# Attention score products of two maps issued alternately, in one Trainium2 layer kernel

### What does this kernel compute?

```
def block(args):
    q_blk, i = args                       # 128 queries
    s = jnp.einsum('bhmqd,bhmkd->bhmqk', q_blk, kt, preferred_element_type=jnp.float32)
    s = jnp.where(mask, s, NEG_INF)       # causal
    p = jax.nn.softmax(s, axis=-1)
    a = p[:, :, 0] - lam * p[:, :, 1]
    return jnp.einsum('bhqk,bhkv->bhqv', a.astype(vt.dtype), vt)
```

### What was edited?

The scores of a unit are now issued by one call: for each bank's width of columns the matmul of map 0 and then that of map 1, and after them the two mask matmuls, each of which reports its map as ready. The call waits for the exponential that frees the second of its two buffers. In the loop over units the calls were score map 0 of u+2, transposes of group 0, score map 1 of u+2, transposes of group 1, values of u-1. They are now transposes of all groups of u, scores of u+2, values of u-1.

```diff
-            def scores(u, m):
-
-                (t, hd), w = UNITS[u], 2 * u + m
+            def scores(u):
+
+                t, hd = UNITS[u]
                 n = P * (t + 1)
-                if w >= 3:
-                    pe.wait_ge(exp_done, w - 2)
-                half = slice(DH * m, DH * m + DH)
+                if u:
+                    pe.wait_ge(exp_done, 2 * u - 1)
                 for c0 in range(0, n, BANK):
                     c1 = min(n, c0 + BANK)
-                    pe.matmul(PS[w % 3][:, c0:c1], qT[half, hd, P * t:P * t + P], kT[half, hd, c0:c1],
-                              start=True, stop=(c1 < n))
-                pe.matmul(PS[w % 3][:, n - P:n], identb[:, :], causal[:, :], start=False, stop=True)\
-                    .then_inc(s_ready, 1)
+                    for m in range(2):
+                        half = slice(DH * m, DH * m + DH)
+                        pe.matmul(PS[(2 * u + m) % 3][:, c0:c1], qT[half, hd, P * t:P * t + P], kT[half, hd, c0:c1],
+                                  start=True, stop=(c1 < n))
+                for m in range(2):
+                    pe.matmul(PS[(2 * u + m) % 3][:, n - P:n], identb[:, :], causal[:, :], start=False, stop=True)\
+                        .then_inc(s_ready, 1)
...
             for u in range(2):
-                for m in range(2):
-                    scores(u, m)
+                scores(u)
...
-                for group in range(2):
-                    if u + 2 < H * T:
-                        scores(u + 2, group)
-                    if group <= UNITS[u][0] // 4:
-                        turn_weights(u, group)
+                for group in range(UNITS[u][0] // 4 + 1):
+                    turn_weights(u, group)
+                if u + 2 < H * T:
+                    scores(u + 2)
                 if u:
                     values(u - 1)
```

### Where does the old version spend its time?

One profiled execution on the slowest core, in us unless ns is written; L12 is line 12 of the kernel. 1 busy time (PEld: TensorE's weight loads), 2 busy tenths in 40 slices (PEclk: granted clock), 3 DMA queues, 4 the chain that ended last, 5 costly groups with the idle time before them and its releaser, 6 DMA issues.

```text
span 1342.0 us, 15278 instructions
## 1 busy us (share of the span) xinstructions
PE 1164.7 (87%) x5248; PEld 912.2 (68%) x5249; DVE 853.9 (64%) x819; ACT 686.6 (51%) x829; POOL 409.3 (30%) x454
## 2 busy tenths in 40 slices
PE   5999999999999899913999898998998998999970
PEld 4888888645656688812777776777777777777750
DVE  5322166655567332274778786887887887887856
ACT  5222211343466312130767776687787777777640
POOL 4056089622157300160112221232232321312210
PEclk9999999955799699955999998999999999999995
DMA  8111110300000310140898998999999988989839
GB/s 284 59 48 47 50 29 1 126 0 0 1 1 1 126 47 32 66 169 26 316 330 313 355 333 298 333 362 347 365 348 347 357 326 314 355 296 325 322 137 375
DMA packets 117257, 267.33 MB, mean 199 GB/s; under 512 B 15073, under 2 KB 15713, under 8 KB 117217
## 3 DMA queue, kind: packets, MB, share of 16 engines
q1 hardware_dynamic: 106272, 245.82, 50.3%
q0 software_dynamic: 9792, 16.80, 3.5%
q10 hardware_dynamic: 1152, 4.19, 0.8%
HBM read 259.96 MB, written 25.69 MB: 213 GB/s over the span
## 4 chain that ended last, share of the span: by engine, by line
PE 76%; DVE 9%; issue 5%; DMA 4%; POOL 3%; ACT 3%; POOLq 0%; DVEq 0%; SPq 0%; ACTq 0%
PE ps L1373 10%; PE ps L1246 10%; PE ps L1248 10%; PE ps L1247 10%; PE ps L1221 7%; PE ps L1147 6%; PE ps L1378 4%; PE ps L1157 4%; PE ps L1159 4%; PE ps L1158 4%; PE ps L1241 3%; DMA ew_raw<-in_expert_w_down 2%; DVE hid L1114 2%; ACT actT_hi L596 1%; POOL rp L492 1%
## 5 line engine op out<-in xcount | busy, mean ns | idle before, releaser
L1097 DVE TENSOR_TENSOR ew_lo<-ew_raw,ew_hi 128x2048 fp32r<-128x2048 f32 x193 | 433.6, 2288 | 79.6 <-ACT ew_hi L596 79.6
L596 ACT ACTIVATE ew_hi<-ew_raw 128x2048 fp32r<-128x2048 f32 x198 | 369.2, 1916 | 61.7 <-DMA ew_raw<-in_expert_w_down 58.4
L1246 PE MATMUL ps<-ew_hi,xT_hi 128*128 128x512 f32 x528 | 206.7, 392 | 2.5 <-DVE xT_lo L1102 2.5
L1248 PE MATMUL ps<-ew_hi,xT_lo 128*128 128x512 f32 x528 | 206.5, 391 | 0.0
L1247 PE MATMUL ps<-ew_lo,xT_hi 128*128 128x512 f32 x528 | 206.4, 391 | 0.0
L574 POOL DMA_INDIRECT expert_rows<-y,idx x33 | 64.2, 1944 | 243.0 <-DVE y L1122 243.0
L1157 PE MATMUL ps<-w_hi,hn_lo 128*128 128x512 f32 x320 | 125.7, 393 | 1.2 <-DVE w_lo L815 1.2
L1159 PE MATMUL ps<-w_hi,hn_hi 128*128 128x512 f32 x320 | 125.1, 391 | 0.0
L1158 PE MATMUL ps<-w_lo,hn_hi 128*128 128x512 f32 x320 | 125.1, 391 | 0.0
L1373 PE MATMUL ps<-ew_hi,actT_hi 128*128 128x512 f32 x264 | 112.8, 427 | 10.0 <-ACT actT_hi L596 10.0
L1246 PEld LDWEIGHTS ps<-ew_hi,xT_hi 128*128 128x128 f32 x528 | 99.7, 189 | 23.6 <-issue 2.9
(11 more groups left out here) (235 smaller groups left out, 1966.3 us busy)
## 6 DMA issues: line engine op xcount, KB each, us to landing
ew_raw<-in_expert_w_gate SPq DMA_DIRECT2D x66, 1024.0 KB, 8.1
ew_raw<-in_expert_w_up SPq DMA_DIRECT2D x66, 1024.0 KB, 9.1
ew_raw<-in_expert_w_down SPq DMA_DIRECT2D x66, 1024.0 KB, 6.4
w_raw<-in_w_in SPq DMA_DIRECT2D x40, 256.0 KB, 2.7
yin<-expert_rows SPq DMA_DIRECT2D x8, 1024.0 KB, 12.0
xin<-in_x SPq DMA_DIRECT2D x8, 512.0 KB, 8.1
wo_raw<-in_w_out SPq DMA_DIRECT2D x1, 4096.0 KB, 12.8
h<-in_x SPq DMA_DIRECT2D x8, 512.0 KB, 6.7
```

The costliest lines, as they stand in the source:

```text
L596: return nc.scalar.activation(dst, src, ACT.Copy)
L1097: dve.tensor_tensor(ew_lo[:, c, :], ew_raw[:, c, :], ew_hi[:, c, :].bitcast(F32), ALU.subtract)\
L1246: pe.matmul(dst, hi, w_hi, start=first, stop=False)
L1248: return pe.matmul(dst, lo, w_hi, start=False, stop=last)
```

### What were the times without the change?

| | |
|---|---|
| time, median of three runs | 1343.95 us (1342.76 to 1346.14) |
| span of the profiled execution | 1342.0 us |
| attention stage in that span | about 266 to 450 us |
| TensorE busy, whole span | 1164.7 us (87%) |
| L1221, score matmuls | 192 records, 103.4 us, mean 656 ns |

### What was predicted before the run?

TensorE was taken to bound the attention stage. To the 1343 us of before, 52 us for the now serial loop and 10 us for the clock were added, giving 1405 us, range 1368 to 1440.

### What happened to the run time?

Change in run time: +3.0%.

The changed kernel takes 1378.94 us (median of four runs, 1377.95 to 1391.21) against 1343.36 us for the kernel before, run four times on the same chip beside it: slower by 3.0%, ratio 1.0304 with a 95% interval of 1.0253 to 1.0354. The spans differ by 1377.6 - 1342.0 = 35.6 us. All of it arises in the attention stage. From the first score matmul to the first transpose of `att`, which ends the loop over units, it was 265.8 to 448.1 us, 182.3 us; it is now 266.0 to 485.1 us, 219.1 us.

What follows compares the result with a forecast made beforehand.

Steps and rivals of the forecast that it cites:

- the cost of the loop: Attention stage: maxima, combination, transposes and scores become serial, 8.7 us a unit where it was 5.7; 52 us in all.
- The saving in the scores: Attention scores: the two maps overlap, five slots of eight remain, about 2.1 us for 896 columns; saves 1.3 us.
- The short and the middle units: Attention loop: 10 us lost in the sixteen short units, some 17 in the eight with 640 and 768 columns.
- The long units: Attention loop: the eight units with 896 and 1024 columns lose 25 us in all.
- The term for the clock: Attention loop: gaps may keep TensorE at half clock, doubling 3.8 us in eight units; 30 us, about a third counted.
- the only cover left: Attention loop: only a unit's values, no longer the next map's scores, cover the transposes' wait for the combination.

### Why was the prediction right in direction and range, and too high by 26 us?

Slower was forecast, at 1405 us within 1368 to 1440; 1378.9 us was measured, 35.6 us more than before where 61 us more had been forecast. The forecast added 52 us for the loop and 10 for the clock; by blocks of units the stage lost 36.7 us, the clock's part included. So the mechanism was right and the cost of the loop was sized too high.

**The main cause is the new loop order of TensorE against an unchanged order of VectorE.** This was the core of the forecast, and it held. The transposes of unit u now stand ahead of the scores of u+2 and so follow directly on the scores of u+1, save for the values. They wait for the combination of u, which VectorE makes only after both maxima of u+1. In a unit of 1024 columns at full clock, VectorE's work is the chain from 416.85 to 421.69 us, 4.84 us; transposes and the copy between them take 2.0 us and scores with masks 2.1 us, and a unit takes 8.91 us where it took 6.48. TensorE waited 28.4 us for the combination where it had waited 5.6 us. Three runs show that the order is the cause and not the pairing. With the new loop order alone in the kernel before, nothing paired and no wait added, the time was 1403.9 us, 57 us more than the 1347.1 us of before. With VectorE's order alone changed in the changed kernel, so that the combination comes ahead of the maxima, the time was 1300.5 us. With the pair of the changed kernel merely put ahead of the transposes it was 1326.1 us.

**The saving in the scores was taken too small.** The forecast let the second record of one map run beside the first of the other and kept five slots of eight: 2.1 us of 3.4 for 896 columns. The trace shows 1.70 us, all eight records in the time of four; for 1024 columns the two maps take 1.92 us where each took 1.91. The reason given for the overlap was that the maps use different rows of the array. The traces fit it: the four records of one map, all on the same rows, take 1.91 us one after another, and eight on both halves take 1.92 us. The Trainium skill, "TensorE: Matmul & The Clock Gate", section "Part 3: Packing small matmuls", says that matmuls in different row groups run at once, and the trace agrees.

**At full clock the overlap gave back little, because both maps then became ready together.** With the new loop order alone, VectorE takes 3.0 us from the end of a unit's scores to the transposes (450.05 to 453.09 us), since map 0's maximum has run under map 1's scores. In the changed kernel it takes 4.8 us: a maximum and a head output of 1.4 us together now come behind the scores as well, and a small step of the combination took 0.9 us in place of 0.3 beside a GpSimd instruction. The overlap saves 2.0 us in scores and masks and 1.8 us of it is lost there, so the unit only goes from 9.25 to 8.91 us. In whole kernels it is worth more, as scores at half clock save twice as much and the clock differed too: without it, by a mask matmul put between the maps, the kernel took 1413.1 us in place of 1376.8.

**The short and the middle units were charged too much.** Forecast were 10 us for the sixteen units up to 512 columns and 17 for the eight of 640 and 768; measured were 2.7 us and 10.6 us. The blocks of 384 and of 640 columns came out even, 25.0 us against 24.8 and 30.7 against 30.8. They ran at half clock, 0.50 granted, nearly throughout in both kernels, where the overlap saves twice as many microseconds of TensorE and VectorE's part of the loop is no longer. The units of 768 columns lost 10.7 us, and the clock, at half for 20.1 of their 35.3 us where it was for 9.2 of 24.6 before, has a part in that.

**The long units came out as forecast, 25 us against 12.4 + 11.0 = 23.4, but partly by luck.** A unit of 896 columns was put at 8.7 us. One wholly at full clock, from 378.96 to 387.52 us, took 8.56 us, but 1.0 us of that was the small step of the combination (L928) that took 1.25 us beside a GpSimd instruction. Without it VectorE's part is 3.8 us (4.2 was forecast), transposes and copy 1.9 (as forecast) and scores and masks 1.9 (2.6 was forecast): 7.5 us. By the differences between matmuls at half and at full clock, moments at half clock added an estimated 4.6 us in the eight units, and such stretched steps of VectorE 4.1 us. That leaves about 15 us for the loop itself where 25 were forecast; two things that this term did not count filled the rest.

**The term for the clock was near in size, but the clock did not stay at half.** It was feared that with a gap in every unit it might, and 10 us, a third of the full price, were counted. Over the twelve long units the mean granted clock fell from 0.94 to 0.86. The kernel before was at full without a break from 350.7 us; the changed one was at full only for short times before 374 us, and dropped to half again for 3.4 us each near 388, 405 and 432 us. TensorE was busy at half clock for 25.7 us of this stretch, where it was for 9.2 before. At full clock that work takes half the time, so the clock can have cost at most about 8 us more than before, by this estimate; some of it lay off the chain. The units of 768 columns show it: two of them, with their scores at half clock, took 8.8 and 8.9 us here, and the same two took 6.8 and 7.1 us at full clock in the kernel with all of map 0 issued ahead of map 1. That gaps alone keep the clock at half is refuted by the changed kernel with the scores put ahead of the transposes: TensorE was busy for 59 to 77% of each stretch of 10 us from 286 to 416 us there, and the clock was at full in nearly all of them.

**The wait for two buffers is real but was covered.** In the changed kernel it ended a wait of TensorE once, for 2.9 us. Put alone into the kernel before, it cost 15.5 us (1364.05 against 1348.51), 1.3 us in a full-clock unit. It shows only where the wait for VectorE does not come first. The values, named in the forecast as the only cover left, themselves waited 31.4 us for a head output that VectorE makes after a maximum; they run beside VectorE's part of the loop, so this lay off the chain.

Still open: the 53 and 78 us by which the two repairs (scores ahead of the transposes, and VectorE's order changed) fall below the changed kernel hold a share that came from an earlier rise of the clock. In the first of them TensorE's busy time fell by 35 us and its waiting by 19 us. The 57 us lost by the new loop order alone hold such a share too, with 0.69 granted over the long units. Why the clock rose earlier or later was not tried, nor was whether GpSimd's instructions hold VectorE up.

### What carries over to other kernels?

When an engine's instructions are put in a new order, read the program order of the engine that it waits for as well: here the same TensorE program, paired scores and new order together, cost 36 us against the old VectorE order and, the clock's share included, gained 47 us (1347.1 to 1300.5) against a matching one. Work that follows a joint result needs something else in front of it; if two products are made to finish together, whatever ran under the second of them moves onto the chain. Compare units at one level of the granted clock before reading a difference of whole times.

### What did the runs show of the hardware beyond what was expected?

- **Independence of the two halves of the array.** Two sets of matmuls on rows 0-63 and 64-127 took 1.92 us together, where each took 1.91 us, and it made no difference whether they were issued alternately or all of one half before the other (8.91 us a unit both ways, 1378.9 and 1376.8 us). The Trainium skill, "TensorE: Matmul & The Clock Gate", section "The mechanism", says that matmuls start and end strictly in program order; with the first half issued whole, that rule would have left little to overlap, and the measured 1.99 us for eight records does not fit it. The measurement decides here.
- **One full-array matmul between them ends it.** With the mask of all 128 rows (0.23 us) between the halves, scores and masks took 4.2 us in place of 2.2, and the time was 1413.1 us in place of 1376.8. The Trainium skill, "TensorEngine Tiling (Array Packing)", section "Key Properties", says that a change of tiling mode drains the engine. The 4.2 us fit that, but no run here tells a drain from the mask simply needing both halves.
- **A fully busy TensorE stayed at half clock.** In the kernel before it was busy without a break from 296 us on and still granted 0.50 until about 350 us; with the scores put ahead of the transposes it was busy for 60 to 64% between 286 and 306 us and granted full clock:

```profile
326.00:336.00 10.00, 10.00 (x28) 5.75 (x27) 4.28 (x9) 2.42 (x6) 0.12 (x1) 0.50 0.00 0
336.00:346.00 10.00, 10.00 (x29) 6.16 (x29) 4.12 (x8) 2.82 (x7) 0.00 (x0) 0.50 0.00 0
```

```profile
286.00:296.00 10.00, 6.01 (x40) 3.83 (x40) 4.96 (x13) 6.07 (x14) 5.92 (x3) 1.00 0.00 1
296.00:306.00 10.00, 6.39 (x45) 3.85 (x41) 5.33 (x14) 5.49 (x13) 5.95 (x3) 1.00 0.01 2
```

The first fence is the kernel before, the second the one with the scores ahead, both by stretches of 10 us with the granted clock third from the end. What raises the clock in one and not the other was not found.

- **VectorE steps of the combination that lasted as long as a GpSimd instruction beside them.** A 128x1 instruction with a usual 0.22 us took 0.88 and 1.25 us in the changed kernel, and both times ended within 0.01 us of a GpSimd instruction. Such steps occur in the kernel before as well (21.2 us for 32 of these instructions, against 17.9 after), where TensorE had other work meanwhile; with VectorE on the chain they count in full.
